# Residual loads as events of their own on SyncE, and a new written order up to group 2

## The diff under test

The residual load leaves the `fin` event and becomes an event `yl` of its own on SyncE. In groups from 2 on it stands directly ahead of the store event where it stood before; in EARLY, `yl2` and `yl3` and the event `ot1` are placed by hand. EARLY is written anew, the zero-tile matmuls of HOT are spread anew (54 before and after), and the PSUM copies of the transposed tiles 0, 3 and 5 change their engine (VectorE now copies 1 to 5, before 0, 1, 2 and 4).

```diff
@@ -32,7 +32,7 @@
 
 ON_PE = ("gb", "xtr", "lat", "ctr", "wa", "qa", "qr", "qt", "v", "ga", "wf", "pim", "pi", "pg", "ot", "op", "lot", "lop")
 XT_DMA = 7
-XT_DVE = (0, 1, 2, 4)
+XT_DVE = (1, 2, 3, 4, 5)
 RAW_PS = 7
 QT_DMA = 3
 AHEAD = 2
@@ -47,22 +47,24 @@
     "mean1": 0.73, "pm1": 0.84}
 PROJECT = {
     "ot": 0, "op00": 0.22, "op01": 0.44, "ssq0": 0.54, "op10": 0.56, "op11": 0.64, "fin0": 0.92, "ssq1": 0.98,
-    "fin1": 0.99}
+    "fin1": 0.99, "yl0": 0.9199, "yl1": 0.9899}
 
 EARLY = """
-    sq0 sq1 gb2 xs0 gb0 load1 rot1 xs1 gb1 rot0 sq2 xtr0 lat0 xtr1 xs2 load0 load2 cn0 sq3 lat1 xtr2 ctr0 xs3
-    cn1 cn2 lat2 sq4 xtr3 xs4 ctr1 sq5 ctr2 wa0 wa1 xtr4 xs5 lat3 qr00 qa00 lat4 cn3 load3 qr01 sq6 sq7 y xtr5
-    ga00 cn4 v00 xs6 load4 ga10 xtr6 sq8 ga01 qt0 lat5 load6 ctr3 lat6 cn5 ctr4 qr10 qa01 xtr7 pg00 cn6 qa10
-    qr11 ctr5 ga11 v01 qa11 qt1 wf5 xtr8 wf4 wf2 wf7 wf0 wf1 wf3 qr20 ctr6 wf6 pg01 xs7 xs8 v10 ot0 pim pi00
-    sc000 qr21 pi01 sc001 win00 sc010 qt2 win01 pv000 sc011 v11 sc100 qa20 pv001 sq9 v20 sc101 ao00 lat7 lat8
-    pi10 mean00 pv010 sc102 v21 win02 xtr9 win03 pm00 sc103 pv011 ctr7 mean01 cn7 cn8 xtr10 pi11 ao01 qr30 load5
-    pm01 ctr8 sc110 pv100 sq10 v30 pv101 pg10 win10 pg11 xs9 sc111 win11 qr31 win12 pv102 qa30 qa21 ao10 pv103
-    op000 op001 op010 v31 xs10 sc112 ssq0 mean10 win13 pm10 pv110 op011 qt3 ssq1 fin0 fin1 mean11 sc113 pm11
-    pv111 qa31"""
+    xs0 gb1 gb2 sq0 gb0 sq1 load1 xs1 xtr0 rot0 sq2 xtr1 load0 sq3 lat0 lat1 xs2 xtr2 lat2 xs3 cn0 rot1 cn1 cn2
+    xtr3 load2 ctr0 sq4 ctr1 xs4 wa0 sq5 wa1 v00 ctr2 qr00 sq6 xtr4 xs5 cn3 lat3 lat4 qr01 ga01 load3 ctr3 load4
+    qa00 ga00 ga10 cn4 xtr5 ga11 ctr4 xtr6 y load6 xs6 sq7 qt0 lat5 qr10 cn5 xtr7 cn6 v01 lat6 pg00 xtr8 qa01
+    qr11 qa10 ctr5 v10 wf7 wf1 wf0 wf3 wf2 wf5 qt1 wf4 wf6 sq8 pg01 xs7 ctr6 pim pi00 sc000 xs8 qr20 pi01 qr21
+    ot0 v11 sc001 sc010 qa20 pv000 v20 win00 pv001 xtr9 win01 ao00 sc011 sc100 qt2 sc101 yl2 v21 mean00 sq9 lat7
+    pv010 win02 pv011 win03 lat8 qa11 qa21 pi10 load5 ctr7 mean01 cn7 sc102 pi11 ao01 cn8 qr30 pv100 ctr8 sc103
+    sc110 xs9 pm00 pm01 v30 win10 sc111 sq10 pv101 qa30 pg11 pg10 xs10 qr31 win11 mean10 pm10 pv102 pv103 ao10
+    sc112 v31 qa31 sc113 op000 op001 ssq0 op010 win12 fin0 win13 pv110 op011 yl3 ssq1 mean11 xtr10 pm11 ot1 fin1
+    qt3 pv111"""
 
 HOT = {
-    ("xtr", 0): 8, ("lat", 1): 4, ("wa", 0): 2, ("ctr", 1): 6, ("lat", 5): 2, ("xtr", 1): 2,
-    ("ga", 0, 0): 4, ("v", 0, 0): 2, ("qr", 1, 0): 2, ("lat", 4): 2, ("lat", 0): 8, ("xtr", 5): 2, ("xtr", 3): 10}
+    ('xtr', 0): 3, ('ctr', 1): 6, ('xtr', 1): 5, ('xtr', 4): 2, ('lat', 2): 4, ('ctr', 0): 3, ('xtr', 3): 4,
+    ('qr', 0, 0): 3, ('qa', 0, 1): 2, ('lat', 1): 2, ('lat', 3): 6, ('ga', 0, 1): 2, ('wa', 0): 2, ('lat', 0):
+    1, ('pg', 0, 0): 3, ('ga', 1, 1): 1, ('ctr', 4): 1, ('ctr', 5): 1, ('qt', 0): 1, ('xtr', 2): 1, ('qr', 1,
+    1): 1}
 
 
 def event_of(name):
@@ -107,6 +109,9 @@
             out.append((at, ("ot", p)))
         elif k[:2] == "op":
             out.append((at, ("op", p, int(k[2]), int(k[3]))))
+        elif k[:2] == "yl":
+            if p < NP - 2:
+                out.append((at, ("yl", 2 * p + 2 + int(k[2]))))
         else:
             out.append((at, (k[:-1], 2 * p + int(k[-1]))))
     return out
@@ -145,6 +150,7 @@
         if p + AHEAD < NP:
             beside += latents(p + AHEAD)
         steps = attention_steps(p)
+        beside = [(at, e) for at, e in beside if e not in ev]
         fill = in_order(beside)
         total = sum(columns(e) for e in fill) + sum(columns(("sc",)) + columns(("pv",)) for _ in steps)
         share = dict((e, at) for at, e in beside)
@@ -173,7 +179,7 @@
     ev += [("lop", 0, 0)] + late + [("lop", 0, 1), ("lop", 1, 0), ("lot", 1), ("lop", 1, 1)]
     ev += [("add", i, hf) for i in range(2) for hf in range(2)] + [("last", 0), ("last", 1)]
 
-    for k in ("sq", "xs", "xtr", "lat", "cn", "ctr", "qr", "qt", "win", "mean", "pm", "ssq", "fin", "op", "sc", "pv", "ao"):
+    for k in ("sq", "xs", "xtr", "lat", "cn", "ctr", "qr", "qt", "win", "mean", "pm", "ssq", "fin", "yl", "op", "sc", "pv", "ao"):
         mine = [e for e in ev if e[0] == k]
         assert mine == sorted(mine), k
 
@@ -1225,12 +1231,13 @@
                     for i in range(2):
                         e.dma_start_transpose(out=aoT[p % 2][:, :, 128 * i:128 * i + 128],
                                               in_=ao[p % 2][:, i, :]).then_inc(d_aoT[p % 2], 16)
+                elif kind == "yl":
+                    j = ev[1]
+                    if j >= 3:
+                        e.wait_ge(d_out[j % 3], 16 * (j // 3))
+                    y_load(j)
                 elif kind == "fin":
                     j = ev[1]
-                    if j + 2 < NT - 2:
-                        if j >= 1:
-                            e.wait_ge(d_out[(j - 1) % 3], 16 * ((j - 1) // 3 + 1))
-                        y_load(j + 2)
                     e.wait_ge(s_fin, j + 1)
                     e.dma_start(out=out_d[128 * j:128 * j + 128, :], in_=y[j % 3][:]).then_inc(d_out[j % 3], 16)
                 elif kind == "last":
```

## The program it belongs to

```python
u = rmsnorm(h, norm_g) @ w_in            # 2048 tokens x 1024, projected to 1984 columns
pool_in, pool_gate, c_q, c_kv, k_r, attn_gate = split(u)
pool_out = silu(pool_gate) * pool_mixer(pool_in, pool_w, pool_scale)   # windows 2, 4, 8, 16
q = rmsnorm(c_q, q_norm_g) @ w_q_b       # 4 heads, 128 + 64 rotary
kv = rmsnorm(c_kv, kv_norm_g) @ w_kv_b
attn = softmax(q k / sqrt(192), keys of earlier or the same 64-token chunk) @ v
mix = concat(pool_out, silu(attn_gate) * attn) @ w_out
return rmsnorm(h + mix, final_norm_g)    # 16 meta tokens in front are dropped
```

## The kernel as it stood

| what | us |
|---|---|
| median of 3 runs | 341.03 (339.34 to 384.17) |
| the profiled execution, its time | 339.29 |
| the profiled execution, span of the slowest core (core 3) | 337.7 |
| span of the fastest core (core 7) | 327.4 |
| TensorE matmul busy, core 3 | 313.0 (93%) |
| DVE, ACT, POOL busy, core 3 | 200.8, 208.3, 60.3 |
| mean granted TensorE clock, cores 0 to 7 | 0.984 (core 3) to 0.993 |
| DMA in the chain that ended last | 18% |

### Its profile

How to read it: one execution, slowest core, us unless ns; L and a number is a source line. 1 busy time by engine, 2 the same in 40 slices (tenths; PEclk the granted TensorE clock), 3 DMA queues, 4 the chain that set the end, 5 groups by cost and what they waited for, 6 DMA issues and landing times.

```text
span 337.7 us, 7992 instructions; the slowest of 8 cores (327.4 to 337.7 us)
## 1 busy us (share of the span) xinstructions
PE 313.0 (93%) x2361; PEld 197.5 (58%) x2361; DVE 200.8 (59%) x450; ACT 208.3 (62%) x440; POOL 60.3 (18%) x128
## 2 busy tenths in 40 slices
PE   6899897989899579999999999999999999999990
PEld 2246466848558245675567556856677556865650
DVE  1367636787786548747883778256752466055735
ACT  2437575788545535678577857566767547675624
POOL 3473650033112201003100210020000000000002
PEclk9999999999999959999999999999999999999997
DMA  7979999678849843486166113700067002400113
GB/s 133 180 153 216 222 156 180 214 128 210 135 58 266 152 104 93 77 236 112 33 137 193 31 35 77 232 6 1 17 152 208 2 0 96 127 0 3 61 66 124
DMA packets 34667, 39.07 MB, mean 116 GB/s; under 512 B 24993, under 2 KB 26673, under 8 KB 34626
## 3 DMA queue, kind: packets, MB, share of 16 engines
q1 hardware_dynamic: 32034, 31.09, 35.9%
q0 software_dynamic: 2448, 6.95, 14.0%
q10 hardware_dynamic: 144, 0.52, 0.6%
HBM read 31.34 MB, written 8.39 MB: 118 GB/s over the span
## 4 chain that ended last, share of the span: by engine, by line
PE 66%; DMA 18%; SPq 4%; issue 4%; DVE 3%; POOL 2%; ACT 2%; DVEq 0%; ACTq 0%; POOLq 0%
PE bank L648 16%; PE bank L589 13%; PE bank L564 12%; PE bank L670 8%; PE bank L536 6%; DMA wag<-w_ag 5%; DMA wpiT<-w_piT 4%; PE bank L471 4%; DMA wo<-w_o 3%; DMA out<-y 2%; DMA aoT<-ao 2%; PE bank L611 2%; DMA xt<-meta 1%; DMA xnT<-xs 1%; PE bank L500 1%
## 5 line engine op out<-in xcount | busy, mean ns | idle before, releaser
L797 ACT ACTIVATE pTb<-bank 128x512 bf16<-128x512 f32 x128 | 74.6, 596 | 32.6 <-PE bank L648 29.0
L648 PE MATMUL bank<-qa,keys 128*128 128x512 bf16 (+1 forms) x160 | 55.3, 362 | 0.0
L648 PE MATMUL bank<-qr,keys 128*128 128x512 bf16 (+1 forms) x160 | 55.2, 362 | 0.0
L670 PEld LDWEIGHTS bank<-Vaug,pTb 128*128 128x128 bf16 x512 | 39.1, 99 | 23.3 <-issue 1.4
L670 PE MATMUL bank<-Vaug,pTb 128*128 128x129 bf16 x512 | 49.1, 222 | 0.1
L1088 POOL TENSOR_SCALAR stat<-stat 128x1 f32<-128x1 f32 (+1 forms) x31 | 9.5, 306 | 213.9 <-DVE junk L1066 137.2
L1028 DVE TENSOR_TENSOR y<-bank,y 128x512 f32<-128x512 f32 x28 | 19.3, 688 | 32.8 <-PE bank L589 32.8
L589 PE MATMUL bank<-wo,aoT 128*128 128x512 bf16 x112 | 29.6, 388 | 5.8 <-DMA aoT<-ao 5.8
L536 PE MATMUL bank<-wag,xnT 128*128 128x512 bf16 x128 | 30.2, 379 | 1.0 <-DMA wag<-w_ag 1.0
L564 PE MATMUL bank<-xnT,wpi 128*128 128x256 bf16 x256 | 30.1, 273 | 0.0
L856 DVE SCALAR_TENSOR_TENSOR xs<-xt,stat,gin 128x1024 bf16<-128x1024 f32 (+1 forms) x17 | 21.6, 1279 | 14.2 <-POOL stat L1091 10.4
(11 more groups left out here) (133 smaller groups left out, 497.4 us busy)
## 6 DMA issues: line engine op xcount, KB each, us to landing
xt<-x SPq DMA_DIRECT2D x15, 512.0 KB, 6.4
y<-x SPq DMA_DIRECT2D x14, 512.0 KB, 4.6
out<-y SPq DMA_DIRECT2D x14, 512.0 KB, 5.1
wo<-w_o POOLq DMA_DIRECT2D x4, 512.0 KB, 10.3
rot<-rot_t SPq DMA_DIRECT2D x8, 128.0 KB, 6.0
wag<-w_ag POOLq DMA_DIRECT2D x2, 512.0 KB, 14.1
wpg<-w_pg POOLq DMA_DIRECT2D x2, 512.0 KB, 10.4
wpiT<-w_piT POOLq DMA_DIRECT2D x2, 512.0 KB, 12.8
```

What stands on the lines that cost most here:

```text
L648: ins = e.matmul(s_bank(st)[:, cols], lhsT=keys[:, half, which], rhs=of(q), start=(half == 0 and k == 0), stop=(half == 1), skip_group_che ...
L670: ins = e.matmul(o_ap(p, hp, h, i, 0, 129), lhsT=pt[:, 256 * h + 128 * i:256 * h + 128 * i + 128], rhs=Vaug[:, m, 2 * hp + h, 0:129], star ...
L797: e.activation(out=pt[:, :], in_=s[:, 0:512], func=AF.Exp, scale=SCALE).then_inc(s_ex, 1)
```

## Expected

TensorE was taken to bound the kernel, with matmuls 313.0 of core 3's 337.7 us. 341.0 minus 6.1 (hole 3.6, clock 2.5) plus 1.5 for gate weights gave 336.4, put lower at 335.5 us, range 328 to 342.

## Measured

The edit saved 1.3% of the run time.

With the change the kernel takes 335.06 us (median of 6 runs; 340.23 us before, 6 runs): a ratio of 0.9868, 95% interval 0.9832 to 0.9904. It is faster by 1.3%, clear of the noise, and the time lies 0.4 us from the forecast. Each median holds one execution in a slower state of the chip (384.17 us before, 388.58 us after), which every ratio here leaves out.

What follows compares the result with a forecast made beforehand.

Steps and rivals of the forecast that it cites:

- The cause of the gain: Start of group 2: SyncE issues the transposition at 111.74 us, output complete at 108.1, behind a load waiting for a store.
- The size of it: Start of group 2: transposition lands 3.6 us sooner, the 5.75 us hole shrinks to about 2 us, worth 3.6 us.
- The clock: Around group 2's start: clock loss of 0.5 and 2.9 us should mostly go with the hole, another 2.5 us.
- What is given back at the start: Gate weights issued behind the latent stages of tiles 1 and 2 and read earlier: 1 to 2 us lost.
- its case for a slower kernel: Late gate weights open an 8 us hole around 40 us, clock falls, group 2 gains 3 us: 347 us; slower by over 2%: 0.09.
- the earlier first store: SyncE, ahead of group 2: first store moves forward by several events; no gain of its own was put down.
- The forecast's own sum: Whole kernel: 341.0 minus 6.1 plus 1.5, so 336.4 us.
- the last 0.9 us down to 335.5 us: Whole kernel: put a little lower, at 335.5 us, as the hole differs between cores and the slowest has most of it.

Runs made afterwards that it cites:

- the last two runs: New order with SyncE's old order, tile 0's final scaling directly ahead of tile 1's: 0.9916; kernel before with tile 0's final scaling, store and residual load earlier: 0.9934.

## Review

### Why the prediction was right in its number, and where its steps were off

**The cause of the gain: right.** The forecast was that the transposition of group 1's attention output was held back on SyncE by a residual load that waited for a store, and that this opened TensorE's hole at the start of group 2. The main cause of the measured outcome is this lag, from the output to its landed transposition. It was 11.7 us on the slowest core before and is 3.8 us on the slowest core now, and over the cores of eight kernels a lag of up to 6.7 us cost nothing, while above that the rest of the span grew with it. In the kernel before, with that one transposition moved ahead of the second store and nothing else, the kernel took 333.65 us against 339.74 us, a ratio of 0.9791 (0.972 to 0.9863), with a delay of 0.1 us on every core.

**The size of it: too small.** The forecast moved the issue by 3.6 us, kept the landing time of 6.2 us, and so left 2 us of the hole; with the clock it counted 6.1 us. On core 3, as between the slowest cores, the part of the span behind the output fell by 8.1 us, from 229.6 to 221.5 us, and no hole was left. The landing was not a constant. Behind a load and a store the two transpositions took 7.6 and 6.2 us on core 3; with nothing issued in the 3.5 us ahead of them they take 2.4 and 4.0 us there, and 2.4 and 2.5 us on the slowest core now. The first store went from 6.2 to 2.7 us in the same way. The Trainium skill, in "DMA: Bandwidth & Descriptors", section "Issuing engines are not separate DMA queues", says that DMAs started by the scalar, sync and gpsimd engines all run on the same 16 engines and interleave; the transfers that landed sooner with fewer others beside them, 2.7 against 6.2 us for the store, agree. The same page says, in "Anatomy of one DMA — SWDGE (gpsimd) path", that a wait on a semaphore is made by the issuing sequencer before dispatch, not by the DMA engines; SyncE's stop from 104.9 to 110.9 us, with all that stood behind it, agrees.

**The clock: right in kind.** The forecast counted 0.5 and 2.9 us of loss from a granted clock of 0.95 and 0.71 behind the hole. With TensorE's wait of 5.8 us gone, core 3 has 8.1 us less behind the output, so 2.3 us came on top of the wait; after the change both windows stand at 1.00, the upper level of 2.4 GHz.

**What is given back at the start: right in sign, mis-sized, and laid to one cause too readily.** The forecast had 1 to 2 us lost to the gate weights. TensorE does wait for them now, 1.3 to 4.6 us on seven cores (before 1.5 us at most), and on the slowest core the clock falls to a mean of 0.73 over the ten microseconds behind the wait. The output of group 1 came 2.3 us later in the mean of the cores (109.1 against 106.8 us) and 3.5 us later on the slowest, which is another core than before. Most of the 2.3 us is not wait but clock: TensorE's waits up to there grew by 0.5 us in the mean, and the clock, whole on all cores before, fell on five of eight, a loss of 1.5 us in the mean. The forecast named such a fall only in its case for a slower kernel and left it out of its sum. But with those weights issued earlier the kernel took 336.95 us, a ratio of 0.9895 (0.9832 to 0.9957), and the output came no sooner (109.7 us): the gate weights were still waited for on two cores, for 3.2 and 3.6 us, and on others the wait turned up at the pooling weights, 3.0 us on one core that had waited 3.6 us for the gate weights. Which part of the new order makes the start later was not separated; it stays open. The start also differs from one execution to the next: in the old order with only SyncE changed the output came at a mean of 107.6 us, with the clock falling on some cores there too, and on another chip the new order with the two stores issued close to each other had a mean of 106.3 us. So part of the 2.3 us may lie between executions.

**What was credited: incomplete.** The forecast priced one cure, the transposition moved ahead of the second store. It named the earlier first store too, but put nothing down for it, and that is a second cure. With SyncE put back in its old order and all other engines in the new one, the kernel still took 335.24 us, a ratio of 0.9842 (0.9748 to 0.9936). The new order sends the first store ten microseconds behind the load that it used to follow; it lands in 2.9 us, before SyncE has to wait for it. The transposition then leaves 0.1 us after the output, even though it stands last. With the two stores put together again in that order, SyncE waited for the store again, but the store still landed in 2.6 to 2.7 us, just as the output was complete, and the transposition left 0.9 us late. In the old order with the first store earlier, but still directly behind the residual load and two loads of x, and now ahead of two transpositions, the store took 7.1 to 9.4 us and the ratio was 0.9934 (0.9891 to 0.9977); the delay was gone on five cores and up to 1.3 us on the others. So the old hole was built of three things: the transposition stood behind a wait for a store, that wait came close behind the store, and the store landed slowly. The first taken away alone closes the hole. The last was taken away only together with the other engines' order, and that left 0.9 us of delay. The middle one could not be taken away by itself, as the moved store landed more slowly. The change takes away all three. Of what slowed the first store, 5.7 to 6.6 us before, the residual load 0.7 us ahead of it is one part: elsewhere a load 0.4 us ahead, with nothing else of SyncE's in flight, went with 4.9 to 5.5 us. Two loads of x and the query transpositions had left ahead of it too; their share was not separated.

**Why the number is so close: in part luck.** Two misses cancel between the slowest cores, 2.0 us more won and 2.0 us more lost (8.1 and 3.5 us against 6.1 and 1.5 us). On core 3, which the forecast worked with, nothing was lost at the start, and its span fell from 337.7 to 329.5 us. The forecast's own sum was 336.4 us, 1.3 us above the result; the last 0.9 us down to 335.5 us were a guess that the slowest core holds most of the hole. And it started from 341.0 us, a median of three executions, where six gave 340.2 us.

### What to carry to other kernels

In a queue that executes in order, put a transfer that the busiest engine waits for ahead of every wait that belongs to slack work, such as the reuse of an output buffer; here one transposition moved ahead of one load and one store gave a ratio of 0.9791. The same order of load, store and transposition stands in the later groups of both kernels, where TensorE waits for no transposition: there the consumer has slack, and the order costs nothing. Measure the lag from the data being ready to its being landed, core by core, against the slack that the consumer has: it says both whether a cure works and when a second cure will add nothing. When a landing time goes into a sum, look at what left the queue just ahead of it, because it moves with that traffic.

### What the runs showed of the hardware that was not expected

A store of 512 KB landed in 2.6 to 3.0 us when the residual load had left 8 us or more before it and nothing else of SyncE's was in flight (the first store on 32 cores of four kernels). It took 4.7 to 7.0 us when a load of 512 KB had left 0.4 us ahead of it (the second store in the kernel before and in the last two runs), 4.8 to 6.6 us with a load 0.7 us ahead and the query transpositions ahead of that, and 7.1 to 9.4 us when three loads had left in the 2.5 us before it and two DMA transpositions followed it. SyncE's own traffic is not all of it: between 268 and 281 us, with nothing else of SyncE's in flight, one store took 3.3 to 5.6 us on the 64 cores, and what slows it there is not shown. DMA transpositions suffer alike: the pair for one attention output had landed 3.8 us after the output at the best and 9.4 us at a delay of only 1.7 us behind a load and a store.

The eight cores do the same work, yet reached the end of group 1's attention output up to 8 us apart (104.4 to 112.6 us in one execution). Over the 64 cores most of the spread goes with TensorE's waits ahead of that point, 7.2 to 13.7 us, and with the clock lost there, 0 to 3.4 us. Which core is slowest changes from execution to execution: in five executions of the kernel after it was core 2, 4, 1, 0 and 5.
